# Swapped halves of keys and queries copied on ScalarE, bias rows of the prompt scores on 32 rows of the array, own forget product in four column groups

## The chip, the cores and the metric

The kernel runs on all 8 cores of one Trainium2 chip, one program with its own data on each core and no exchange between them. The time is device microseconds of the slowest core. Before the change it was 501.25 us, the median of 3 runs (500.72 to 502.49).

## The reference

One inference step of a two-layer decoder trunk, for a prompt of 1024 tokens and for 8 samples of 4 new tokens each with 4096 cached tokens. All numbers are float32. Layer 0 projects the normed tokens once, and splits the columns over forgetting-attention heads (q, k, v, a forget value and a gate) and retention heads (q, k with a rotary phase, v and a gate). Layer 1 is a gated MLP that mixes positions inside chunks of 128. The parts that the change touches:

```python
def rope(x, pos):                      # retention queries and keys, 64 wide, halves of 32
    ...
    x1, x2 = xf[..., :half], xf[..., half:]
    return jnp.concatenate([x1 * cos - x2 * sin, x1 * sin + x2 * cos], axis=-1).astype(x.dtype)
...
    logf = jax.nn.log_sigmoid((ff + b_f).astype(F32))      # ff: 8 forget columns of the projection
...
        s = jnp.einsum('bqhd,bkhd->bhqk', qi, k, preferred_element_type=F32) * FOX_SCALE
        s = s + ci[..., :, None] - c[:, :, None, :]        # c: running sum of logf
        s = jnp.where(kpos[None, :] <= qpos[:, None], s, -jnp.inf)
        p = jax.nn.softmax(s, axis=-1).astype(v.dtype)
```

## The kernel before

Each core owns one prompt chunk of 128 tokens and one sample of 4 tokens; these 132 tokens are its "own" columns (`NO`). Features lie along the 128 partitions, own tokens along the free axis. The seven other chunks are projected on each core again as far as its attention needs them, in split products: an operand is cut into a high and a low part in a format that TensorE takes in one pass (`F32R`), and three products are added. Plain float32 products take two passes.

The order on each engine is written out by hand: `build` chains three stages, `project`, `attend` and `finish`, and each has one function per engine (TensorE, SP for transfers, GpSimd, ScalarE, VectorE). Engines meet only in semaphores. PSUM has eight banks; `Banks.open` (L62) waits until the earlier use of a bank was read, `single` (L202) hands out banks 0 and 1 in turn (or 0 to 3), so a product waits for the reader of the product two before it.

**Own forget product** (L521 to L525). Eight products of 128 rows and 8 columns (the heads) with 132 own tokens, added up in bank 6. VectorE copies the sum out (L941), adds the bias and begins the log-sigmoid. Ahead of it on TensorE stand the forget products of the other chunks (L516, L517), whose end starts SP's reload of the prompt, seven transfers of 512 KB (L605). ScalarE (L735) and VectorE (L955) cut these in two; in the same order ScalarE takes the four query products (`fq`, L653), which TensorE makes right behind the own forget product. The state products `g_t` (L538 to L540) need all seven, from 180 us on.

**Prompt scores** (`scores`, L258). For two heads at a time: the causal mask, four query-key products on 64 rows for each head (two heads side by side on rows 0 to 63 and 64 to 127), then the bias of the keys: `sel` picks a head's row out of `bias` (L276). `bias` holds, in rows 0 to 7 and again in 64 to 71, the high part of the 8 heads' biases for 1024 keys, and in rows 32 to 39 and 96 to 103 the low part; the other rows are zero. One bias product on 64 rows for 512 keys takes both parts. VectorE fills the rows with four operations (L972 to L978). The first pair of heads is scored inside the `g_t` products (L558), the other three in the loop of `attend`.

**Attention loop** (`attend`, c = 0 to 3). TensorE does, for two heads each time, own projections and state products, the transposes of the probabilities (L1085) and the weighting of the values (L1098); VectorE finds the greatest score (L1531), ScalarE does the exponentials (L1448) and the scaling (L1455). The last projections in the loop are the retention queries `rq` and two gate tiles `rg`.

**Rotation and own scores** (L1170 to L1250). A rotated query or key is x cos + partner sin, where the partner is x with the halves of each 64 features swapped and the upper half negated. TensorE makes the partner as a product with a 128 x 128 permutation (`partner`, L1181, banks 6 and 2). VectorE then has four operations for the keys and six for the queries (`turn`, L1623 to L1645), behind the forget sums of the cached tokens (L1609 to L1615) and ahead of the bias sums of the new tokens (L1647). Between the partners TensorE transposes the values (`turn_values`, L1190; for the new tokens in banks 4 and 5, which held the transposed forget values and the sums that VectorE reads at L1609 and L1612), then transposes cached keys (`turn_past`, L1135), makes a gate tile, transposes the decayed keys (L1218), scores cached keys (`score_past`, L1148), makes the own scores in two halves with a gate tile between (L1231), the scores of the new tokens (L1236), and the state products (L1246).

**Transfers.** SP issues them in the order of the text. In `attend` the constants of the retention part (14 of them, L1376) follow the weights `G_RV + 1`; GpSimd gathers the cached pages, the keys from the end of the attention loop on. From 357 us on SP loads 1 MB weights into four slots, each when TensorE has done with the slot's last use.

Of the kernel before, what the change touches and what calls it, by code (L numbers as in the profile page):

```python
# [7 lines left out]
F32 = mybir.dt.float32  # L8
F32R = mybir.dt.float32r
I32 = mybir.dt.int32  # L10
ALU = mybir.AluOpType
# [4 lines left out]
P = 128  # L16
# [37 lines left out]
CONSTANTS = 14  # L54
# [82 lines left out]
def build(nc, a):  # L137
    S = nc.alloc_semaphore
    with ExitStack() as whole:
# [118 lines left out]
        def scores(pe, c):  # L258
# [72 lines left out]
def project(nc, a, S, tensors, e):  # L331
# [5 lines left out]
    with ExitStack() as ctx:  # L337
# [68 lines left out]
        k_dec_ready, bias_ready = S("k_dec_ready"), S("bias_ready")  # L406
        qk_squared, fq_ready, fk_ready = S("qk_squared"), S("fox_q_ready"), S("fox_k_ready")
# [4 lines left out]
        def tensor(pe):  # L412
# [148 lines left out]
        def sync(sp):  # L561
# [48 lines left out]
            e.store(sp, "o_logf", log_f[:, NPT:SEQ + DL])  # L610
            e.load_weights(sp, G_RV)
# [176 lines left out]
        def vector(dve):  # L788
# [152 lines left out]
            dve.tensor_copy(log_f[:, NPT:], banks.one("ff_own", NO)[0:H, :]).then_inc(banks.free("ff_own"), 1)  # L941
            banks.wait_read(dve, "ff_own")
            dve_steps.wait(dve)
            dve_steps.did(dve.tensor_scalar(log_f, log_f, b_ff[:], None, ALU.add))
# [3 lines left out]
            for j in range(NP):  # L948
# [45 lines left out]
            dve.tensor_copy(e.k_new[:], fk_t[:, :, P:NO]).then_inc(fk_ready, 1)  # L994

# [14 lines left out]
def attend(nc, a, S, tensors, e):  # L1010
# [4 lines left out]
    with ExitStack() as ctx:  # L1015
# [33 lines left out]
        perm, mean_of = sb("perm", [P, P]), sb("mean_of", [P, P])  # L1049
# [16 lines left out]
        q_ready, k_ready = S("ret_q_ready"), S("ret_k_ready")  # L1066
        centred, o_squared, o_root, o_taken = S("o_centred"), S("o_squared"), S("o_root_ready"), S("o_taken")
# [8 lines left out]
        def tensor(pe):  # L1076
# [101 lines left out]
            for i in range(4):  # L1178
                banks.wait_read(pe, ("rq", (G_RQ, i)))

            def partner(name, src, b):  # L1181
                use = ("partner", name)
                banks.open(pe, use, b)
                flat = src[:].rearrange("p c t -> p (c t)")
                for half in range(2):
                    mm = pe.matmul(banks.one(use, 2 * BANK)[:, BANK * half:BANK * half + 2 * NO], perm[:],
                                   flat[:, 2 * NO * half:2 * NO * half + 2 * NO], start=True, stop=True)
                mm.then_inc(banks.full(use), 1)

# [34 lines left out]
            for half in range(2):  # L1224
                if half == 1:
                    own(G_RG + 1, "rg", 0)
# [6 lines left out]
                mm.then_inc(banks.full(use), 1)  # L1233
            out = e.single(pe, "scores_new")
# [3 lines left out]
            mm.then_inc(banks.full("scores_new"), 1)  # L1238

# [128 lines left out]
        def sync(sp):  # L1368
            constants = ((perm, "c_perm"), (cos_t, "c_cos_t"), (sin_t, "c_sin_t"),
# [64 lines left out]
        def scalar(act):  # L1434
# [31 lines left out]

            gate(G_RG, 0, rg_t)
# [54 lines left out]
        def vector(dve):  # L1522
# [40 lines left out]

            greatest(0)
# [5 lines left out]
            for c in range(HP):  # L1570
# [8 lines left out]
                take_between(4 * c + 2)  # L1579
                take_output(c)  # L1580
# [26 lines left out]

            banks.wait_written(dve, "f_new")
# [9 lines left out]

            dve.wait_ge(const_landed, 16 * CONSTANTS)
            cos_ = cos_t[:].unsqueeze(1).broadcast_to([P, HP, NO])  # L1620
            sin_ = sin_t[:].unsqueeze(1).unsqueeze(1).broadcast_to([P, 2, 2, NO])

            def turn(name, dst, src):  # L1623
                use = ("partner", name)
                banks.wait_written(dve, use)
                dve.tensor_tensor(dst[:].rearrange("p (b c) t -> p b c t", b=2),
                                  banks.one(use, 2 * BANK).rearrange("p (b c) -> p b c", b=2)[:, :, 0:2 * NO].rearrange(
                                      "p b (c t) -> p b c t", c=2), sin_, ALU.mult).then_inc(banks.free(use), 1)
                dve_steps.did(dve.tensor_tensor(src[:], src[:], cos_, ALU.mult))
                dve_steps.wait(dve)  # L1630
                banks.wait_read(dve, use)

            turn("k", k_rot, e.rk_t)
# [503 lines left out]
```

## Time and profile before

| | |
|---|---|
| Profiled execution | 500.04 us |
| Span of the slowest core (core 6) | 497.7 us |
| Spans of the eight cores | 493.7 to 497.7 us |
| TensorE busy | 484.1 us (97%) |
| TensorE weight loads busy | 430.2 us (86%) |
| VectorE busy | 249.3 us (50%) |
| ScalarE busy | 150.8 us (30%) |
| GpSimd busy | 20.9 us (4%) |
| HBM read, written | 90.07 MB, 1.64 MB |

The profile is one execution of the program; times are counted from the first instruction of a core. In it PE is TensorE, PEld its weight loader, DVE VectorE, ACT ScalarE, POOL GpSimd, SP the engine that issues transfers. A line such as L276 is a line of the kernel; one that a helper records stands for all its callers. A row of a timeline merges neighbours of one line, so its length runs from the first start to the last end; TensorE's ends are modelled, and lie some 0.15 us behind the start of what follows. In brackets stands the idle time before an operation and what ended it.

### The profile page before, as it was taken

How to read it: one execution, taken by the hardware profiler on the slowest of the kernel's cores; microseconds unless marked ns; L12 is line 12 of the kernel's file. 1: busy time of each engine (PE TensorE's matmuls, PEld its weight loads, DVE VectorE, ACT ScalarE, POOL GpSimd, SP SyncE). 2: the span in 40 equal slices, each digit the busy share in tenths (PEclk: the TensorE clock that was granted, in tenths of full speed). 3: DMA queues.
4: the chain of work that ended last, by engine and by line, in shares of the span. 5: the costliest groups of instructions: out<-in, count | busy, mean ns of one | idle time of the engine just before them, and what ended most of it. 6: DMA issues, size and time to landing. Idle time of an engine off the chain costs nothing.

```text
span 497.7 us, 8921 instructions; the slowest of 8 cores (493.7 to 497.7 us)
## 1 busy us (share of the span) xinstructions
PE 484.1 (97%) x3795; PEld 430.2 (86%) x3795; DVE 249.3 (50%) x454; ACT 150.8 (30%) x257; POOL 20.9 (4%) x28
## 2 busy tenths in 40 slices
PE   3999999999999999999999989999999999999997
PEld 3988888888887988878898978886899999999997
DVE  3788775428235578723464463358224146744200
ACT  3733140032122495123334131354014114412100
POOL 0000000000000000004000420120000000000000
PEclk9999999999999999999999998999999999999999
DMA  8938032005000835009916899976997989857881
GB/s 214 330 120 218 6 101 91 1 1 167 3 1 1 227 116 168 24 0 272 283 62 209 260 309 341 305 267 215 297 308 234 278 296 297 278 226 248 278 304 63
DMA packets 20030, 92.28 MB, mean 185 GB/s; under 512 B 4072, under 2 KB 6256, under 8 KB 11544
## 3 DMA queue, kind: packets, MB, share of 16 engines
q1 hardware_dynamic: 17352, 74.67, 47.5%
q0 software_dynamic: 2352, 16.91, 10.6%
q8 instruction: 30, 0.49, 0.4%
q10 hardware_dynamic: 288, 0.14, 0.1%
q14 instruction: 8, 0.07, 0.1%
HBM read 90.07 MB, written 1.64 MB: 184 GB/s over the span
## 4 chain that ended last, share of the span: by engine, by line
PE 93%; DVE 3%; ACT 2%; DMA 1%; issue 0%; another core or an unknown queue 0%; ACTq 0%; DVEq 0%
PE psum L223 38%; PE psum L436 8%; PE psum L438 8%; PE psum L437 8%; PE psum L1144 3%; PE psum L538 2%; PE psum L540 2%; PE psum L539 2%; PE psum L471 2%; PE psum L1160 2%; PE psum L270 2%; PE psum L1109 1%; PE psum L1098 1%; PE psum L1085 1%; PE psum L1338 1%; DMA k_dec<-x_own_t 1%
## 5 line engine op out<-in xcount | busy, mean ns | idle before, releaser
L223 PE MATMUL psum<-h,weights 128*128 128x132 f32 x768 | 87.4, 276 | 0.0
L223 PEld LDWEIGHTS psum<-h,weights 128*128 128x128 f32 x768 | 86.9, 190 | 0.0
L223 PE MATMUL psum<-h_own,weights 128*128 128x132 f32 x576 | 69.2, 278 | 0.2 <-ACT v_all L705 0.2
L223 PEld LDWEIGHTS psum<-h_own,weights 128*128 128x128 f32 x576 | 66.4, 190 | 2.5 <-issue 1.8
L436 PE MATMUL psum<-w_high,h_high 128*128 128x512 f32 x168 | 68.1, 406 | 0.0
L438 PE MATMUL psum<-w_high,h_low 128*128 128x512 f32 x168 | 66.4, 395 | 0.0
L437 PE MATMUL psum<-w_low,h_high 128*128 128x512 f32 x112 | 44.4, 397 | 0.0
L438 PEld LDWEIGHTS psum<-w_high,h_low 128*128 128x128 f32 x168 | 31.8, 189 | 7.3
L436 PEld LDWEIGHTS psum<-w_high,h_high 128*128 128x128 f32 x168 | 31.7, 188 | 6.8
L1942 DVE TENSOR_TENSOR normed<-psum,rs 128x132 f32<-128x132 f32 x48 | 14.2, 295 | 43.0 <-PE psum L223 41.0
L223 PE MATMUL psum<-m,weights 128*128 128x132 f32 x256 | 29.0, 276 | 0.0
L223 PEld LDWEIGHTS psum<-m,weights 128*128 128x128 f32 x256 | 28.9, 190 | 0.0
L437 PEld LDWEIGHTS psum<-w_low,h_high 128*128 128x128 f32 x112 | 21.1, 188 | 4.7
L538 PE MATMUL psum<-kd_high,h_high 128*128 128x512 f32 x56 | 22.3, 399 | 0.2 <-DVE h_low L955 0.2
L437 PE MATMUL psum<-w_low_v,h_high 128*128 128x512 f32 x56 | 22.2, 396 | 0.0
L540 PE MATMUL psum<-kd_high,h_low 128*128 128x512 f32 x56 | 21.8, 390 | 0.0
L539 PE MATMUL psum<-kd_low,h_high 128*128 128x512 f32 x56 | 21.8, 389 | 0.0
L662 ACT ACTIVATE w_high<-weights,g_own 128x512 fp32r<-128x512 f32 x24 | 16.2, 716 | 8.3 <-DMA weights<-group 6.9
L471 PE MATMUL psum<-h_own,weights 128*128 128x132 f32 x64 | 10.7, 325 | 7.5 <-DVE h_own L835 7.5
L471 PEld LDWEIGHTS psum<-h_own,weights 128*128 128x128 f32 x64 | 10.5, 236 | 8.1 <-issue 7.5
L1531 DVE TENSOR_REDUCE top<-psum 128x1 f32<-128x1024 f32 x8 | 9.8, 1219 | 15.2 <-PE psum L276 15.2
L819 DVE SCALAR_TENSOR_TENSOR w_low<-weights,g_own,w_high 128x512 fp32r<-128x512 f32 x16 | 11.0, 746 | 11.6 <-ACT w_high L662 11.6
(343 smaller groups left out, 707.6 us busy)
## 6 DMA issues: line engine op xcount, KB each, us to landing
weights<-group SPq DMA_DIRECT2D x50, 1024.0 KB, 6.7
weights<-group SPq DMA_DIRECT2D x5, 768.0 KB, 12.4
x_again<-x_before SPq DMA_DIRECT2D x7, 512.0 KB, 8.6
scratch<-x_before_t SPq DMA_DIRECT2D x6, 512.0 KB, 7.7
weights_apart<-group SPq DMA_DIRECT2D x3, 768.0 KB, 7.7
weights<-group SPq DMA_DIRECT2D x3, 512.0 KB, 10.5
x_own<-x_own_t SPq DMA_DIRECT2D x1, 528.0 KB, 14.7
weights<-group SPq DMA_DIRECT2D x2, 256.0 KB, 4.5
```

Of the source, the lines that this page charges most:

```text
L223: mm = pe.matmul(out[:, 0:NO], w[:, k, P * i:P * i + P], rhs[:, k, :], start=(k == 0), stop=(k == rows - 1))
L436: pe.matmul(banks.one(use), h_high[:, k, tokens], w_high[:, k, :], start=(k == 0), stop=False)
L437: pe.matmul(banks.one(use), h_high[:, k, tokens], w_low[n][:, k, :], start=False, stop=False)
L438: return pe.matmul(banks.one(use), h_low[:, k, tokens], w_high[:, k, :], start=False, stop=(k == KD - 1))
L471: mm = pe.matmul(banks.one(("fv", (G_FV, i)), NO), e.weights(G_FV)[:, k, P * i:P * i + P], h_own[:, k, :], start=(k == 0), stop=(k == KD - 1))
L538: pe.matmul(banks.one(use), x_high[:, j, features], kd_high[:, j, :], start=(j == 0), stop=False)
L539: pe.matmul(banks.one(use), x_high[:, j, features], kd_low[:, j, :], start=False, stop=False)
L540: mm = pe.matmul(banks.one(use), x_low[:, j, features], kd_high[:, j, :], start=False, stop=(j == NP - 1))
L662: act.activation(w_high[:, k, :], e.weights(SPLIT[n])[:, k, :], ACT.Copy, scale=g_own[:, k:k + 1]).then_inc(w_high_ready, 1)
L819: dve.scalar_tensor_tensor(w_low[n][:, k, :], e.weights(SPLIT[n])[:, k, :], g_own[:, k:k + 1], w_high[:, k, :].bitcast(F32), ALU.mult, ALU ...
L1144: mm = pe.transpose(banks.one(use, 2 * BANK)[:, at:at + P], past[j % len(past)][:, f, P * (2 * two + c):P * (2 * two + c) + P], e.ident[:])
L1942: dve.tensor_tensor(normed[(n[0] - 1) % 4][:], banks.one(use, NO), rs1[:], ALU.mult).then_inc(banks.free(use), 1)
```

## The change

Three edits, in one diff.

- The eight own forget products go in turn to rows 0, 32, 64 and 96 of the bank, in four column groups of two products each; VectorE adds the four sums up with three additions.
- `bias` holds high and low part of a head in neighbouring rows (0 to 7 and 8 to 15) and this four times, from rows 0, 32, 64 and 96. A bias product takes 32 rows: rows 32 to 63 (or 96 to 127) for the upper 512 keys, rows 0 to 31 (or 64 to 95) for the lower. The low part is made in rows 32 to 39, and four transfers on SP copy it to the four places, ahead of the weights `G_RV`; rows 32 to 39 get their high part last, on VectorE behind the last key copy.
- The partner products and the permutation go. ScalarE copies each quarter of 32 partitions to the place of its other half, with a sign: the keys in the loop behind heads 2 and 3, after a wait for the retention constants, the queries behind the loop and ahead of the gates. VectorE rotates the keys in the last turn of the loop, ahead of its last output, and the queries right behind the loop, ahead of the forget sums. The second half of the own scores moves behind the scores of the new tokens.

```diff
-CONSTANTS = 14
+CONSTANTS = 13
...
-                    rows = slice(HD * odd, HD * odd + HD)
+                    rows = slice(HD * odd + 32 * half, HD * odd + 32 * half + 32)
                     mm = pe.matmul(banks.one(("s", h), 2 * BANK)[:, cols], sel[rows, h, :], bias[rows, cols],
                                    start=False, stop=True, skip_group_check=True)
...
-                mm = pe.matmul(banks.one("ff_own", NO)[0:H, :], w_ff[:, k, :], h_own[:, k, :], start=(k == 0),
-                               stop=(k == KD - 1))
+                rows = slice(32 * (k % 4), 32 * (k % 4) + H)
+                mm = pe.matmul(banks.one("ff_own", NO)[rows, :], w_ff[:, k, :], h_own[:, k, :], start=(k < 4),
+                               stop=(k >= KD - 4), skip_group_check=True)
...
+            sp.wait_ge(bias_low_ready, 1)
+            for first in (H, 32 + H, HD + H, HD + 32 + H):
+                sp.dma_start(e.bias[first:first + H, :].bitcast(F32), e.bias[32:32 + H, :].bitcast(F32)).then_inc(bias_low_moved, 16)
             e.load_weights(sp, G_RV)
...
-            dve.tensor_copy(log_f[:, NPT:], banks.one("ff_own", NO)[0:H, :]).then_inc(banks.free("ff_own"), 1)
-            banks.wait_read(dve, "ff_own")
+            dve_steps.did(dve.tensor_copy(log_f[:, NPT:], banks.one("ff_own", NO)[0:H, :]))
+            for g in range(1, 4):
+                dve_steps.wait(dve)
+                dve_steps.did(dve.tensor_tensor(log_f[:, NPT:], log_f[:, NPT:], banks.one("ff_own", NO)[32 * g:32 * g + H, :],
+                                                ALU.add))
...
-            dve.tensor_copy(e.bias[HD:HD + H, :], later_f).then_inc(bias_ready, 1)
             dve.wait_ge(bias_ready, 3)
             dve.tensor_tensor(e.bias[32:32 + H, :], later_f, e.bias[0:H, :].bitcast(F32), ALU.subtract).then_inc(
-                bias_ready, 1)
-            dve.wait_ge(bias_ready, 5)
-            dve.tensor_copy(e.bias[HD + 32:HD + 32 + H, :], e.bias[32:32 + H, :].bitcast(F32)).then_inc(bias_ready, 1)
+                bias_low_ready, 1)
+            for first in (HD, HD + 32):
+                dve.tensor_copy(e.bias[first:first + H, :], later_f).then_inc(bias_ready, 1)
...
             dve.tensor_copy(e.k_new[:], fk_t[:, :, P:NO]).then_inc(fk_ready, 1)
+
+            dve.wait_ge(bias_low_moved, 16 * 4)
+            dve.tensor_copy(e.bias[32:32 + H, :], later_f).then_inc(bias_ready, 1)
...
-            banks.wait_read(pe, ("rk_own", (G_RK, 3)))
-            partner("k", e.rk_t, 6)
             turn_values("v_nat", P, slice(0, P))
-            partner("q", rq_t, 2)
             turn_values("v_nat_new", DL, slice(P, NO), 4)
...
+            own_scores(0)
+            own(G_RG + 1, "rg", 0)
             out = e.single(pe, "scores_new")
...
+            own_scores(1)
...
+            def swap_halves(dst, src, ready):
+
+                for first in range(0, P, DK // 2):
+                    other = first ^ (DK // 2)
+                    act.activation(dst[first:first + DK // 2], src[other:other + DK // 2], ACT.Copy,
+                                   scale=-1.0 if first % DK == 0 else 1.0).then_inc(ready, 1)
...
+                if c == 1:
+                    banks.wait_read(act, ("rk_own", (G_RK, 3)))
+                    act.wait_ge(const_landed, 16 * CONSTANTS)
+                    swap_halves(k_rot, e.rk_t, k_partner)
...
+            for i in range(4):
+                banks.wait_read(act, ("rq", (G_RQ, i)))
+            swap_halves(q_rot, rq_t, q_partner)
             gate(G_RG, 0, rg_t)
...
+            def turn(dst, src, ready):
+                dve.wait_ge(ready, 4)
+                dve_steps.did(dve.tensor_tensor(dst[:], dst[:], sin_, ALU.mult))
+                dve_steps.did(dve.tensor_tensor(src[:], src[:], cos_, ALU.mult))
+                dve_steps.wait(dve)
...
+                if c == HP - 1:
+                    dve.wait_ge(const_landed, 16 * CONSTANTS)
+                    turn(k_rot, e.rk_t, k_partner)
+                    dve.tensor_tensor(k_rot[:], k_rot[:], e.rk_t[:], ALU.add).then_inc(k_ready, 1)
+                    dve.wait_ge(k_ready, 1)
+                    dve.tensor_tensor(k_dec[:], k_rot[:], k_decay_t[:], ALU.mult).then_inc(k_ready, 1)
                 take_output(c)
...
+            turn(q_rot, rq_t, q_partner)
...
             banks.wait_written(dve, "f_new")
...
+            take_scores(0)
             banks.wait_written(dve, "scores_new")
...
+            take_scores(1)
```

## Rows read from the trace of the kernel before

**Rows 1.** The spans and mean granted clocks, cores 4 and 6.

```profile
core 4: 497.5 us, clock 1.000
...
core 6: 497.7 us, clock 0.997
```

**Rows 2.** Part 4 of the page: the chain of waits by engine.

```profile
PE 93%; DVE 3%; ACT 2%; DMA 1%; issue 0%; another core or an unknown queue 0%; ACTq 0%; DVEq 0%
```

**Rows 3.** Timeline of TensorE, 160 to 222 us: start, length, engine, operation, idle before.

```profile
163.39 1.97 PE L523 MATMUL psum<-h_own,w_ff 128*8 128x132 f32 x16
165.29 14.67 PE L223 MATMUL psum<-h_own,weights 128*128 128x132 f32 x128
...
184.33 0.47 PE L538 MATMUL psum<-kd_high,h_high 128*128 128x512 f32 x1 [0.20 <-DVE h_low L955]
```

**Rows 4.** Waits of ScalarE on core 4, 160 to 187 us: total, times, longest.

```profile
ACT h_high L735 <- DMA x_again<-x_before: 0.9, 1, 0.9
```

**Rows 5.** Timeline of TensorE and its weight loader, 215.4 to 218.6 us.

```profile
215.03 0.39 PE L539 MATMUL psum<-kd_low,h_high 128*128 128x512 f32 x1
215.25 0.39 PE L540 MATMUL psum<-kd_high,h_low 128*128 128x512 f32 x1
...
217.84 0.19 PEld L276 LDWEIGHTS psum<-bias,sel 64*128 64x128 f32 x2 [0.24 <-issue]
218.40 0.19 PEld L538 LDWEIGHTS psum<-kd_high,h_high 128*128 128x128 f32 x1 [0.36 <-issue]
```

**Rows 6.** Timeline of VectorE, 160 to 222 us.

```profile
196.84 0.69 DVE L978 CAST bias<-bias 8x1024 fp32r<-8x1024 f32 x1
...
207.35 0.17 DVE L994 COPY k_new<-fk_t 128x16 f32<-128x16 f32 x1
```

**Rows 7.** Timeline of SP, the queue of transfers, 222 to 350 us.

```profile
239.08 0.35 SPq L1376 DMA_DIRECT2D fold<-c_fold  x1
```

**Rows 8.** Timeline of ScalarE, 160 to 222 us.

```profile
183.28 0.66 ACT L761 ACTIVATE scratch<-fk_t 128x528 f32<-128x528 f32 x1
```

**Rows 9.** Timeline of TensorE, 222 to 330 us.

```profile
223.32 5.56 PE L223 MATMUL psum<-h_own,weights 128*128 128x132 f32 x48
...
256.76 1.09 PE L1085 MATMUL psum<-ident,probs 128*128 128x128 f32 x8
...
278.47 3.87 PE L223 MATMUL psum<-h_own,weights 128*128 128x132 f32 x32
...
282.61 1.14 PE L1186 MATMUL psum<-rk_t,perm 128*128 128x264 f32 x4
283.58 1.04 PE L1200 MATMUL psum<-ident,rv_t 128*128 128x128 f32 x8
...
288.72 1.09 PE L1144 MATMUL psum<-ident,past 128*128 128x128 f32 x8 [1.19 <-DVE q_rot L1626]
...
292.58 1.06 PE L1218 MATMUL psum<-ident,k_dec_t 128*128 128x128 f32 x8 [0.96 <-DVE new_bias L1647]
...
295.32 1.08 PE L1160 MATMUL psum<-probs,q_new 128*32 128x128 f32 x32
...
301.28 1.09 PE L1246 MATMUL psum<-scratch 128*64 128x128 f32 x16 [0.59 <-DVE sc_new L1661]
```

**Rows 10.** Timeline of TensorE on core 0, 276 to 304 us.

```profile
286.00 2.06 PE L1144 MATMUL psum<-ident,past 128*128 128x128 f32 x16
```

**Rows 11.** Timeline of VectorE, 222 to 330 us.

```profile
274.88 1.23 DVE L1541 COPY turned<-psum 128x1024 f32<-128x1024 f32 x1 [0.58 <-PE psum L1085]
...
290.79 1.44 DVE L1644 TENSOR_TENSOR q_dec<-q_pad,q_decay_t 64x528 f32<-64x528 f32 x2
```

**Rows 12.** Timeline of ScalarE, 222 to 330 us.

```profile
250.50 1.11 ACT L1448 ACTIVATE probs<-psum,neg 128x1024 f32<-128x1024 f32 x1 [6.26 <-DVE neg L1533]
...
272.90 1.28 ACT L1438 ACT_TABLE_LOAD   x1
...
286.51 0.60 ACT L1459 ACTIVATE scratch<-psum 128x512 f32<-128x512 f32 x1 [0.83 <-remote]
```

More of the change, by code:

```diff
@@ L406, in project @@
         k_dec_ready, bias_ready = S("k_dec_ready"), S("bias_ready")
+        bias_low_ready, bias_low_moved = S("bias_low_ready"), S("bias_low_moved")
         qk_squared, fq_ready, fk_ready = S("qk_squared"), S("fox_q_ready"), S("fox_k_ready")
@@ L940, in vector @@
             banks.wait_written(dve, "ff_own")
-            dve.tensor_copy(log_f[:, NPT:], banks.one("ff_own", NO)[0:H, :]).then_inc(banks.free("ff_own"), 1)
-            banks.wait_read(dve, "ff_own")
+            dve_steps.did(dve.tensor_copy(log_f[:, NPT:], banks.one("ff_own", NO)[0:H, :]))
[3 more added lines that the diff above has]
+                                                ALU.add))
             dve_steps.wait(dve)
+            dve.sem_inc(banks.free("ff_own"), 1)
             dve_steps.did(dve.tensor_scalar(log_f, log_f, b_ff[:], None, ALU.add))
@@ L1066, in attend @@
         q_ready, k_ready = S("ret_q_ready"), S("ret_k_ready")
+        k_partner, q_partner = S("k_partner_ready"), S("q_partner_ready")
         centred, o_squared, o_root, o_taken = S("o_centred"), S("o_squared"), S("o_root_ready"), S("o_taken")
@@ L1176, in tensor @@
             pe.matmul(out[:, 0:H], after[:], past_total[:], start=True, stop=True).then_inc(banks.full("later"), 1)
[L1178 to L1188, printed above, removed]
             def turn_values(name, rows, cols, first=None):
@@ L1223, in tensor, with own_scores @@
             pe.wait_ge(q_ready, 2)
-            for half in range(2):
-                if half == 1:
-                    own(G_RG + 1, "rg", 0)
+            def own_scores(half):
                 use = ("scores", half)
@@ L1368, in sync @@
         def sync(sp):
-            constants = ((perm, "c_perm"), (cos_t, "c_cos_t"), (sin_t, "c_sin_t"),
+            constants = ((cos_t, "c_cos_t"), (sin_t, "c_sin_t"),
                          (q_decay_t, "c_q_decay_t"), (k_decay_t, "c_k_decay_t"), (decay_new, "c_decay_new"),
@@ L1562, in take_probs @@
                 take(("p_t", h), turned_both[:, SEQ * (h % 2):SEQ * (h % 2) + SEQ], 2 * BANK)
+            cos_, sin_ = (t[:].unsqueeze(1).broadcast_to([P, HP, NO]) for t in (cos_t, sin_t))
+            def turn(dst, src, ready):
[3 more added lines that the diff above has]
+                dve_steps.wait(dve)
             greatest(0)
@@ L1605, in take_past @@
                     banks.free(use), 1)
+            turn(q_rot, rq_t, q_partner)
+            dve.wait_ge(cleared, 1)
+            halves = (slice(0, DK), slice(DK, 2 * DK))
+            for odd, rows in enumerate(halves):
+                dve_steps.did(dve.tensor_tensor(q_pad[rows, :, odd, :], q_rot[rows], rq_t[rows], ALU.add))
+            dve_steps.wait(dve)
+            for odd, rows in enumerate(halves):
+                dve.tensor_tensor(q_dec[rows, :, odd, :], q_pad[rows, :, odd, :], q_decay_t[rows], ALU.mult).then_inc(
+                    q_ready, 1)
             banks.wait_written(dve, "f_new")
@@ L1617, in vector @@
                                   s_bias_ready, 1)
[L1619 to L1633, printed above, removed]
-            dve.tensor_tensor(k_rot[:], k_rot[:], e.rk_t[:], ALU.add).then_inc(k_ready, 1)
-            dve.wait_ge(k_ready, 1)
-            dve.tensor_tensor(k_dec[:], k_rot[:], k_decay_t[:], ALU.mult).then_inc(k_ready, 1)
-            turn("q", q_rot, rq_t)
-            dve.wait_ge(cleared, 1)
-            halves = (slice(0, DK), slice(DK, 2 * DK))
-            for odd, rows in enumerate(halves):
-                dve_steps.did(dve.tensor_tensor(q_pad[rows, :, odd, :], q_rot[rows], rq_t[rows], ALU.add))
-            dve_steps.wait(dve)
-            for odd, rows in enumerate(halves):
-                dve.tensor_tensor(q_dec[rows, :, odd, :], q_pad[rows, :, odd, :], q_decay_t[rows], ALU.mult).then_inc(
-                    q_ready, 1)
             banks.wait_written(dve, "new_sums")
@@ L1654, in vector, with take_scores @@
             dve.wait_ge(decay_landed, 16)
-            for half in range(2):
+            def take_scores(half):
                 use, heads = ("scores", half), slice(4 * half, 4 * half + 4)
@@ L2036, in constants @@
     out["c_cos_t"], out["c_sin_t"] = np.cos(angle), np.sin(angle)
-    perm = np.zeros((P, P))
-    for r in range(P):
-        if r % DK < half:
-            perm[r + half, r] = -1.0
-        else:
-            perm[r - half, r] = 1.0
-    out["c_perm"] = perm
     head = 2 * np.arange(HP)[None, :] + (row // DK)[:, None]
@@ L2058, in constants @@
         for first in (0, 32, HD, HD + 32):
-            sel[first + h, h] = 1.0
+            sel[first + h, h] = sel[first + H + h, h] = 1.0
     out["c_sel"] = sel
```

2 lines of the change are left out of this document (1 added, 1 removed).

## The prediction

> **What bounds the kernel now.** I read the spans of the cores first: cores 6 and 4 end last, with 497.7 and 497.5 us [rows 1]. Core 6 has a mean granted clock of 0.997, core 4 of 1.000, so the end would stay near 497.5 us if core 6 lost its slow stretch. Then the chain of waits: TensorE carries 93% of it, VectorE 3%, ScalarE 2%, DMA 1% [rows 2]. So the reader should count TensorE time, and ask for each piece taken away whether TensorE only meets the next thing it waits for sooner. Then the timelines of the stretches that the diff touches: the own forget product (163 to 185 us), the prompt scores (215 to 262 us), and the stretch from the last head of the attention loop to the state products (274 to 303 us).
>
> The sum is made against the profiled execution: 500.04 us, of which 497.7 is the span and 2.3 lies around it. The median of the runs, 501.25 us, is 1.2 above it; that difference is carried over unchanged.
>
> **Own forget product in four column groups.** Now its 16 passes (8 products of two) run one behind the other from 163.39 to the next product's start at 165.29: 1.90 us [rows 3]. After, they stand in four groups of 32 columns. The row that shows such groups is the scoring of the cached keys: 32 passes of 128 columns in 1.08 us, 0.034 a pass [rows 9]; 16 passes of 132 columns by it are 0.56. TensorE gains 1.3 here. It doesn't keep all of it: at 184.33 it already waits 0.20 for VectorE's second part of the reloaded prompt [rows 3], which follows ScalarE's copies, and these follow seven loads. The loads are started by the forget products of the earlier tokens, which the change leaves where they are. On core 4 ScalarE already waits 0.9 for one of them [rows 4], so nothing is gained there. On core 6 it waits for none, its copies hang behind the query products, and most of the 1.3 can come. As core 4 is only 0.2 behind core 6, the slowest core gains little: term 0.3 (bounds 0 and 1.3). VectorE's three more additions on 8 rows stand in a stretch in which it goes on to wait for ScalarE; they cost nothing, and without that cover no more than the 1.3 that the product gains.
>
> **Bias on 32 rows.** Four bias products for each pair of heads, four pairs of heads. Now two products on 64 rows each run at a time. The second two take up their weights at 217.84, and the next full-array weights follow at 218.40 [rows 5]: 0.56, which is two passes of 512 columns at 0.22 (the full-array passes start 0.22 apart, at 215.03 and 215.25 [rows 5]) and 0.1 of gap. If all four run together, one 0.22 per pair of heads goes: 0.9 us in all. Against it: where the shape changes from 64 rows to the full array, the new weights are not taken up under the running product, but 0.36 after the weight loader fell idle [rows 5]. By that row a change from 64 to 32 rows has a gap of its own, 0.1 until the array is empty and 0.1 for a load that nothing hides, and the 0.22 is used up. I take 0.1 for all four; bounds -0.8 (the four loads one behind the other as well, 0.2 a pair of heads) and 0.9.
>
> The Trainium skill, TensorE: Matmul & The Clock Gate, section Why this matters for your kernels, gives a factor of 3.07 for four tiles of 32 rows and 512 columns; by that the four would save some 0.15 a pair of heads, 0.6 in all, an estimate from that page. The Trainium skill, TensorEngine Tiling (Array Packing), section Tiling Modes, says that a change of mode drains the array, which speaks against a gain, since the 64-row products stand right before. No row shows a change from 64 to 32 rows; the gap before the full array agrees with the drain.
>
> What the step adds: four small transfers on SP, ahead of a 2 MB weight load. They wait for the low parts, which VectorE has by about 198 (its last bias operation ends at 197.5 [rows 6]), so the load goes out then; TensorE uses it at 223.32 [rows 9], 25 us on. VectorE's last bias copy stands behind the last key copy of 207.35 [rows 6] and waits there for transfers started some 10 us before. It ends near 208.3; the score products begin some 2 us before 217.84 [rows 5], so 7 us of cover are left, and past that each us of a late transfer is paid in full. The page indices behind it are needed by GpSimd only at about 223.
>
> **Halves swapped by ScalarE.** Two partner products go, of keys and of queries, four passes each; the first takes from 282.61 to 283.58 [rows 9]: 1.9 us for both. Three waits change:
> - 1.19 us before 288.72, for the rotated query [rows 9]. It goes, but only the die that ends last has it: core 0 runs the same sixteen transposes through without one [rows 10]. Core 6 has it because finished products are seen late there: ScalarE's copy of the second half of the values starts at 286.51, "remote" [rows 12], though the eight transposes of both halves began at 283.58 and ended 1.04 later [rows 9]. This lateness will meet the next wait (the bias sums of the new tokens need ScalarE's read of the first half). I count 0.2 of the 1.19.
> - 0.96 before 292.58, for a bank that VectorE freed behind ten rotation operations [rows 9]. These move ahead into VectorE's idle time; it goes whole.
> - 0.59 before 301.28 for VectorE's new scores [rows 9]. The new order puts the second half of the own scores, about 1.0, between, so it goes; that half waits for ScalarE's gate instead, about 0.2.
>
> What is late next: VectorE is free at 276.1 [rows 11] and now does the last output (0.3) and ten rotation operations of 0.72 [rows 11] before it reads the transposed forget values, at about 283.7. TensorE without the first partner product wants their bank at about 283.5: 0.3 of new wait, and 0.1 for the second bank. ScalarE's four query copies of 0.66 each (a copy of 528 elements a row took that [rows 8]) start when the last query tile is read, about 274.3, ahead of VectorE's copy at 274.88 [rows 11], and end by 277.0; a table load of 1.28 [rows 12] comes behind them, and the first gate ends near 278.6, where TensorE wants its bank at 278.47 [rows 9]: about 0.1. The four key copies stand in ScalarE's 6.26 us of idle time before 250.50 [rows 12]: nothing, while the constants land in time (the third rival).
>
> Sum of this part: 1.9 + 0.2 + 0.96 + 0.59 - 0.2 - 0.4 - 0.1 = 2.95. Bounds: 1.2 (the new waits held by 1.8 more, as late as that copy starts) and 4.1 (the whole 1.19, no gate wait).
>
> **The sum:** 0.3 + 0.1 + 2.95 = 3.4 us. Behind 303 us the gathers of values and the weight loads into four slots are started by TensorE's own progress and move with it. 500.04 - 3.4 = 496.6; on the median, 501.25 - 3.4 = 497.8 us.
>
> **Rivals.** *All of it comes:* late signals meet no wait, the reloaded prompt is in time on the slowest core, 32-row products overlap: 1.3 + 0.9 + 4.1 = 6.3, time 495.0. For it: core 6 shows 1.3 and 4.1 without a DMA wait. Against: core 4 [rows 4] and the gap in [rows 5].
> *It is given back:* signals stay late on the die that ends last and the swap brings its lower bound, 1.2; the bias products lose 0.8 to drains, the forget product brings nothing: 0.4, time 500.9. For it: the 0.83 and 1.19 of [rows 9, 12] lie on that die. Against: the products taken away are plain TensorE time.
> *Slower, by one mechanism:* the key swap waits on ScalarE for all 13 constants, ahead of the exponentials of heads 4 and 5, which begin at 250.50 [rows 12]. The last constant was issued at 239.08 [rows 7]; its landing is in no row. The swap takes 2.6, two exponentials of 1.11 [rows 12] and a scaling with their sums about 3.6, and head 4's transposes begin at 256.76 [rows 9]; so TensorE feels a landing past about 250.3. A landing 17 us after the issue, at 256, would hold it 5.7 us: 501.25 - 3.4 + 5.7 = 503.5. It decides from a landing at about 255. Against: DMA has 1% of the chain [rows 2].
>
> **How the numbers follow.** A measurement can tell about 0.3%, 1.5 us. Forecast, 497.8 (from 496.2 to 499.7): 0.57. All of it, 495.0 (below 496.2): 0.18. Given back, 500.9 (499.7 to 502.7): 0.18. Slower, 503.5: 0.07. So faster by over 0.3% is the first two, 0.75; within it 0.18; slower 0.07. The range runs from 494.6, a little below the first rival, to 500.9; it leaves out the slower case, a third of the case given back and a twentieth below.
>
> **What would show it.** Forget product: 1.9 becomes 0.5 to 0.6, and the wait near 184 grows to about 0.7 or more. Bias: from the second query-key weights to the next full-array weights no more than 0.1 saved; 0.2 would refute the drain. Partner products: gone, no wait before the second transposes of cached keys, none near 292, a short one before the transposes of the new tokens' values. From the end of the attention loop to the first state product some 3 us less. The prediction is wrong where TensorE waits over 1 us between 240 and 282 us, or waits for weights behind 310 us.

## The result, and the profile of the changed kernel

The changed kernel takes 497.09 us, median of 10 runs, against 501.40 us of the kernel before in as many; the ratio is 0.9909 (95% interval 0.9882 to 0.9935), 4.6 us less (3.3 to 5.9). Forecast were 497.8 us, 3.4 less. One of the ten, 565.5 us, had one die at a mean granted clock of 0.83 to 0.88 and is left out of the ratio. The profiled execution took 496.67 us.

The spans and mean granted clocks of the changed kernel, which stand against [rows 1]:

```profile
core 2: 489.6 us, clock 1.000
core 3: 494.7 us, clock 0.997
core 4: 489.5 us, clock 1.000
core 5: 494.3 us, clock 1.000
core 6: 489.4 us, clock 1.000
core 7: 493.5 us, clock 1.000
```

Three cores end near 489.5, core 3 5.2 us later. Of these 5.2 us, 2.1 stand ahead of everything that the change touches: the own forget product starts at 162.19 on core 4 and at 164.31 on core 3, which in the first 31 us waited 1.7 for weights and 1.6 for the first pieces of the prompt, core 4 for neither. The chain of waits by engine, part 4 of its page (its slowest core, 3), says where to look:

```profile
PE 88%; DMA 4%; ACT 3%; DVE 2%; SPq 2%; issue 0%; ACTq 0%
```

TensorE fell from 93% to 88% of the chain and DMA rose from 1% to 4% [rows 2]. By line, 2% are that first load of the prompt and 2% its reload (`x_again`), so the end now hangs in part on the reload. To see what moved, I cut TensorE's timeline of every core at the same instructions in both kernels. Each number is the difference of two starts:

| stretch on TensorE, us | before | after | moved by |
|---|---|---|---|
| own forget product, to the next product | 1.90 | 0.57 | -1.33 on all cores |
| first query product to the first state product | 14.44 on seven cores, 15.43 on core 4 | 14.44 to 17.60 | 0 to +3.2, core 4 -1.0 |
| scores of two heads, to the next product | 2.92 | 2.89 | -0.03, four times |
| behind the last bias product, to the forget values | 18.74 | 18.97 | +0.23 |
| forget values to the third transposition of cached keys, first die | 19.67 to 19.74 | 16.44 | -3.2 to -3.3 |
| the same, second die | 21.06 to 21.50 | 16.45 to 17.64 | -3.9 to -4.6 |
| from there on, but for stretches at the lower clock | 192.7 to 192.9 | 192.7 to 192.8 | 0 |

**Own forget product.** TensorE's timeline on core 3, 160 to 190 us (start, length, engine, line, operation; idle time before it and what ended that):

```profile
164.31 0.64 PE L525 MATMUL psum<-h_own,w_ff 128*8 128x132 f32 x16
164.87 14.67 PE L223 MATMUL psum<-h_own,weights 128*128 128x132 f32 x128
...
181.73 0.50 PE L540 MATMUL psum<-kd_high,h_high 128*128 128x512 f32 x1 [2.18 <-ACT fg_t L658]
...
183.33 0.63 PE L540 MATMUL psum<-kd_high,h_high 128*128 128x512 f32 x1
```

From 164.31 to 164.87 is 0.56, where [rows 3] have 1.90. But the first state product waits 2.18. The releaser named, ScalarE's copy of the first gate tile, stands on that engine behind its copies of the reloaded prompt; the waits of ScalarE in the same stretch (total, times, longest) name the transfer that these waited for:

```profile
ACT h_high L740 <- DMA x_again<-x_before: 2.2, 2, 2.0
```

It is the wait of [rows 4], then 0.9 on one core. And behind it the state products start 0.43 apart instead of 0.23 (183.33 and the next at 183.76). The busy times of core 3 by stretch, with the granted clock (third number from the end):

```profile
160.00:183.00 23.00, 20.82 (x177) 18.75 (x176) 16.15 (x24) 12.97 (x23) 0.00 (x0) 1.00 0.57 185
183.00:186.50 3.50, 3.50 (x10) 2.73 (x9) 3.17 (x3) 3.48 (x6) 0.00 (x0) 0.51 0.00 0
186.50:200.00 13.50, 13.50 (x61) 11.19 (x60) 9.01 (x11) 8.30 (x10) 0.00 (x0) 1.00 0.02 4
```

Behind the wait the clock was granted at its lower level, 1.2 GHz, until 186.5; the stretch from the first state product to the norms' product took 6.52 us instead of 5.36. The slowest core paid 2.4 for the wait and 1.2 for the clock, and had 1.3 from the product.

**Bias on 32 rows.** The weight loader on core 3, which stands against [rows 5]:

```profile
220.09 0.19 PEld L270 LDWEIGHTS psum<-k_t,fq_turned 64*128 64x128 f32 x2 [0.23 <-issue]
221.05 0.19 PEld L276 LDWEIGHTS psum<-bias,sel 32*128 32x128 f32 x4 [0.76 <-issue]
221.49 0.19 PEld L540 LDWEIGHTS psum<-kd_high,h_high 128*128 128x128 f32 x1 [0.25 <-issue]
```

All four weights are taken up together, but the loader stood idle for 0.76 before them: they were not taken up under the last query-key products.

**Swapped halves.** ScalarE in the attention loop, then TensorE behind it, both core 3:

```profile
247.33 2.64 ACT L1444 ACTIVATE k_rot<-rk_t 32x528 f32<-32x528 f32 x4
253.55 1.12 ACT L1455 ACTIVATE probs<-psum,neg 128x1024 f32<-128x1024 f32 x1 [3.58 <-DVE neg L1547]
```

```profile
281.70 3.87 PE L223 MATMUL psum<-h_own,weights 128*128 128x132 f32 x32 [0.16 <-ACT rg_t L1438]
285.50 0.17 PE L1182 MATMUL psum<-ident,f_new_t 8*4 8x8 f32 x1
285.60 0.39 PE L1188 MATMUL psum<-past_total,after 128*128 128x8 f32 x2
285.84 1.94 PE L1200 MATMUL psum<-ident,rv_t 128*128 128x128 f32 x16
287.71 0.19 PE L1207 MATMUL psum<-f_new,neg_upto 4*4 4x8 f32 x2
287.84 1.97 PE L1156 MATMUL psum<-ident,past 128*128 128x128 f32 x16
...
298.81 1.16 PE L1227 MATMUL psum<-q_pad,k_rot 128*128 128x128 f32 x8
299.90 1.09 PE L1246 MATMUL psum<-scratch 128*64 128x128 f32 x16
```

The key copies begin at once and leave ScalarE idle again for 3.58 us, until VectorE has the next greatest score; the constants had landed. On TensorE the partners are gone, and of the waits of 1.19, 0.96 and 0.59 that core 6 had in [rows 9] none is left, here or on core 6; the gate behind the query copies costs 0.16 in their place. The finished products are still seen late on the second die. The waits of core 5, 284 to 303 us ("remote": the profile names no releaser):

```profile
DVE new_bias L1657 <- remote: 3.9, 1, 3.9
...
PEld psum L1215 <- ACT rg_t L1438: 0.9, 1, 0.9
```

VectorE waits 3.9 us for products that were done. It reads them at 289.96, and TensorE writes their bank again at 290.34: sixteen transposes and a gate tile stand between, so most of the lateness is covered. What is left on core 5 is 1.2 us (17.64 against 16.44): TensorE waits 0.7 for ScalarE's gate, which stands behind ScalarE's own late copies, and the gate tile ahead of it takes 2.25 instead of 1.80, for which no row shows a reason. Cores 4 and 7 keep 0.5 and 0.7, core 6 nothing.

### The profile page after: what moved, and what is told of

Its sections match the earlier page's. It is cut to its first block, busy times and chain, and to the rows that moved or that the text cites. A ratio compares the mean times of both kernels' runs of the same rounds, so it can differ in the third digit from the quotient of the medians.

```text
span 494.7 us, 8919 instructions; the slowest of 8 cores (489.4 to 494.7 us)
## 1 busy us (share of the span) xinstructions
PE 479.7 (97%) x3787; PEld 425.6 (86%) x3787; DVE 250.7 (51%) x458; ACT 156.0 (32%) x265; POOL 21.3 (4%) x28
## 4 chain that ended last, share of the span: by engine, by line
PE 88%; DMA 4%; ACT 3%; DVE 2%; SPq 2%; issue 0%; ACTq 0%
PE psum L223 37%; PE psum L437 7%; PE psum L439 7%; PE psum L438 7%; PE psum L1156 3%; PE psum L540 3%; PE psum L542 3%; PE psum L541 3%; DMA scratch<-x_before_t 2%; DMA x_again<-x_before 2%; PE psum L1172 2%; PE psum L270 2%; PE psum L1121 2%; PE psum L1338 1%; PE psum L1097 1%; PE psum L1110 1%
## 5 line engine op out<-in xcount | busy, mean ns | idle before, releaser
L223 PEld LDWEIGHTS psum<-h_own,weights 128*128 128x128 f32 x576 | 66.4, 190 | 2.5 <-issue 1.2
L472 PEld LDWEIGHTS psum<-h_own,weights 128*128 128x128 f32 x64 | 9.5, 219 | 8.7 <-issue 6.1
```

What stands on the lines that cost most here:

```text
L223: mm = pe.matmul(out[:, 0:NO], w[:, k, P * i:P * i + P], rhs[:, k, :], start=(k == 0), stop=(k == rows - 1))
L472: mm = pe.matmul(banks.one(("fv", (G_FV, i)), NO), e.weights(G_FV)[:, k, P * i:P * i + P], h_own[:, k, :], start=(k == 0), stop=(k == KD - 1))
```

## Experiments

The question behind the result: the forecast was met, but by two errors against each other, or step by step? The theory after the comparison: the swap carries the whole gain; the own forget product gives its 1.33 us back to the reloaded prompt, and on the slow cores more than that; the bias rows are worth 0.1. The rival: each part brings what it takes off TensorE.

**Each part alone.** Three kernels with one part each; the diffs are the parts of the change.

Only the swap:

> The changed kernel with the own forget product and the bias rows put back as they were before; only the halves are swapped by ScalarE. Theory (the swap carries the gain): the stretch from the transposed forget values to the third transposition of cached keys shrinks by 3.2 us on the first die and by 3.9 to 4.6 on the second, of which 0.2 is lost before it to the gate that waits behind the query copies; the time falls by 3.0 to 4.0 us against the kernel before (some 497.4 to 498.4), nearly as much as with the whole change (4.3). Rival (late signals meet the next wait): 1.2 us less, about 500.2. Rival (the own forget product's 1.33 us arrives as well): this kernel stays 1.3 behind the whole change, about 498.4.

Measured: 498.77 against 501.19 us, ratio 0.9951 (0.9911 to 0.9991), 2.5 us less (0.5 to 4.5). The stretch behind the forget values is 16.44 to 16.45 on the first die and 16.8 to 17.6 on the second, the one before it 18.97, as in the whole change. By these stretches the swap does what the theory says on every core; the 2.5 us of the times are less than the 3 to 4 expected, which lie in part within the interval. In its profile the reloaded prompt was waited for on three cores (0.9, 1.5 and 1.9 us), with the forget product as before.

Only the column groups:

> The kernel before with only the own forget product in four column groups. Theory (the reloaded prompt takes it back): the product's stretch goes from 1.90 to 0.57 us on every core, the stretch from the first query product to the first state product grows from 14.44 by 0 to 3 us, and on the core that ends last by 0.8 or more; the time falls by 0 to 0.5 us (500.9 to 501.4). Rival (TensorE keeps it): that stretch stays at 14.44 on the late cores and the time falls by 1.3, to 500.1.

Measured: 502.94 us, ratio 1.0044 (1.0013 to 1.0075): slower by 2.2 us (0.7 to 3.8). Neither time came, though the stretches moved as the theory has it. The product's stretch is 0.57 on every core, and the next stretch is 14.44 on four cores and 16.6 to 17.1 on the other four. Core 7, the last one, in TensorE's timeline and by stretch:

```profile
165.15 0.64 PE L524 MATMUL psum<-h_own,w_ff 128*8 128x132 f32 x16
165.72 14.67 PE L223 MATMUL psum<-h_own,weights 128*128 128x132 f32 x128
182.54 0.50 PE L539 MATMUL psum<-kd_high,h_high 128*128 128x512 f32 x1 [2.15 <-ACT fg_t L654]
```

```profile
183.00:184.00 1.00, 1.00 (x6) 0.82 (x5) 1.00 (x2) 1.00 (x3) 0.00 (x0) 1.00 0.00 0
184.00:185.00 1.00, 1.00 (x4) 0.78 (x3) 1.00 (x2) 1.00 (x2) 0.00 (x0) 0.52 0.00 0
185.00:186.00 1.00, 1.00 (x4) 0.81 (x3) 1.00 (x2) 1.00 (x3) 0.00 (x0) 0.50 0.00 0
```

The wait is longer than the 1.33 that the product saved, and the clock falls to its lower level behind it (0.52, 0.50), on three of the four cores that waited. That is how a product made shorter makes the kernel slower: cores 2, 5 and 7 lose 2.0 to 2.5 us each (wait and clock less 1.33), and the time is that of the slowest. In this profile core 7 also began the product 1.8 late (165.15 against 163.39 on the slowest core of before), ahead of the part; the 2.2 us rest on the ten times.

Only the bias rows:

> The kernel before with only the bias products on 32 rows. Theory (a change of the row shape costs what the side-by-side products save): a pair of heads takes 2.89 instead of 2.92 us, four pairs 0.1 us, the time is the same within what can be measured (501.2 to 501.5). Rival (four products side by side): 2.70 a pair, 0.9 us less in all, 500.5. Rival (four weight loads one behind the other): 3.1 a pair, 0.8 us more, 502.2.

Measured: 501.98 us, ratio 1.0023 (0.9994 to 1.0053), the same; a pair of heads 2.89 instead of 2.92 on every core, as the theory has it.

**Does the start of the reload set the wait?** The reload overwrites `h_low`, and waited for all forget products of the earlier tokens. One piece of 1024 columns lies over two feature blocks only, so it can start when these have been read:

```diff
                     mm = pe.matmul(out, w_ff_parts[:, k, :], h_low[:, k, tokens], ...)
+                    if half == 1 and 0 < k < KD - 1:
+                        mm.then_inc(h_low_used, 1)
...
-            banks.wait_written(sp, ("ff", 1))
             for j in range(NP):
+                if j < NP - 1:
+                    sp.wait_ge(h_low_used, j + 1)
+                else:
+                    banks.wait_written(sp, ("ff", 1))
                 sp.dma_start(x_again[:, j, :], ...)
```

> The changed kernel; each piece of the reloaded prompt now starts when the last forget products that read the memory it overwrites are done, one feature block after the other, so that the first starts some 1.9 us sooner and the last at the same time as now. Theory (the reload's start sets the wait): the stretch from the first query product to the first state product falls from 14.4 to 17.6 us to 14.4 to 15.8, the wait for the reloaded prompt by 1.3 to 1.9 on the cores that have it, and the time by 0.7 to 1.5 us against the changed kernel: about 495.9. Rival (the loads are held by the other transfers under way, the first weights of the gate above all, and land when these are done): the stretch and the time stay, 497.1.

Measured: 494.69 us, ratio 0.9863 (0.9818 to 0.9909). The stretch is 14.44 on all eight cores; no wait is left. The loads take about as long from issue to landing (medians of the cores 7.2 to 10.8 us in the changed kernel, 6.2 to 11.8 in the second run below); they start 2.1 us sooner against the own forget product, on every core. Once more:

> The changed kernel with the earlier reload once more, on the chip of this set. Theory: 494.7 again, against 497.1 to 497.3 of the changed kernel in two sets; no wait for the reloaded prompt on any core. If it comes out at 496 to 497, the four runs of the first time were lucky ones.

Measured: 493.84 us, ratio 0.9855 (0.9833 to 0.9877). TensorE on core 4, its slowest, and SP's issue of the seven loads:

```profile
164.76 0.64 PE L528 MATMUL psum<-h_own,w_ff 128*8 128x132 f32 x16
165.33 14.67 PE L223 MATMUL psum<-h_own,weights 128*128 128x132 f32 x128
...
179.77 0.50 PE L543 MATMUL psum<-kd_high,h_high 128*128 128x512 f32 x1
```

```profile
161.89 4.54 SPq L613 DMA_DIRECT2D x_again<-x_before  x7
```

The same issue in the changed kernel, core 3, where the product starts at 164.31:

```profile
163.53 4.75 SPq L607 DMA_DIRECT2D x_again<-x_before  x7
```

No idle time stands ahead of the state product, where the changed kernel had 2.18. The changed kernel itself, on another chip:

> The changed kernel once more, on the chip of this set, so that the kernels with a part undone stand beside it. If its gain of 4.3 us holds here, about 497.0; wait for the reloaded prompt of 0 to 3 us as in its first profile. If the earlier reload gained only by the chip it ran on, it comes out at 494.7 as that one did.

Measured: 497.32 us, ratio 0.9907 (0.9869 to 0.9946), with waits of 2.1 to 3.2 on four cores. Both runs above were on one chip and this one on another, so it does not rule the chip out by its time, as the expectation has it. Two things speak against the chip: on this one too no core waits with the earlier reload (two versions below), and each ratio is to the kernel before on the same chip. By the ratios (0.9909 and 0.9907 less 0.9863 and 0.9855) the late reload cost the changed kernel some 2.2 to 2.7 us; the intervals partly overlap.

**What the groups are worth when the reload is in time.** The earlier reload with the forget product as before, then the earlier reload in the kernel before, with the groups and without:

> The changed kernel with the earlier reload, but the own forget product as it was before, its passes one behind the other. Theory (once the reload is in time, TensorE keeps what the column groups save): the stretch of the product is 1.90 instead of 0.57 us, the next one 14.44 on every core as with the groups, and the time 1.3 above the earlier reload with the groups (494.7): 496.0. Rival (the groups are worth nothing, the reload alone was the gain): 494.7.

Measured: 495.99 us, 14.44 on all cores: 1.3 above the 494.69 of the same kernel with the groups, which was on the other chip. By the ratios, 0.9890 against 0.9863 and 0.9855, it is 1.4 to 1.8; the 1.33 of the product fits, but the interval (0.9822 to 0.9958) is too wide to show it by the times.

> The kernel before with the own forget product in four column groups and the earlier reload; the swap and the bias rows as before. Theory (the groups made the kernel slower alone, 502.9 against 501.2, because the reload came later than TensorE and the granted clock fell behind the wait): the product's stretch is 0.57, the next one 14.44 on every core, TensorE's clock doesn't fall there, and the time is 1.3 below that of the kernel before, about 500. Rival (the slowdown of the groups has another cause, their order of the sum on VectorE or the clock by itself): it stays above 501.2, near 502.9.

Measured: 499.11 against 500.67 us, ratio 0.9966 (0.9931 to 1.0002). The stretch is 14.44 on every core and the clock stays up there. The groups that cost 2.2 us alone come out 1.7 us below the kernel before (-0.1 to 3.5 less), and the two intervals (up to 1.0002 here, from 1.0013 alone) don't overlap: the late reload was what made the groups slow. That they gain is not shown by the times alone.

> The kernel before with only the earlier reload. Theory (before the change the reload is late by 0 to 1 us on a core now and then): 0 to 0.7 us below the kernel before, 500.5 to 501.2, so that most of what the earlier reload brings the changed kernel (some 2.4 us) is the wait that the column groups opened. Rival (the earlier reload gains by itself): 2 us or more below, 499 or less.

Measured: 500.27 us, ratio 0.9984 (0.9969 to 0.9999), 0.8 us less, a little over what was expected, and 1.2 above the same with the groups. So the earlier reload by itself is worth little, and the groups by themselves less than nothing; together with the swap and the bias rows they bring 1.4 to 1.5% (ratios 0.9863 and 0.9855).

All profiles together: in 24 cores with the old reload and no groups (before, the swap alone, the bias alone) five wait there, for 0.5 to 1.9 us; in 32 with the old reload and groups, 21 wait, up to 3.2; in 56 with the earlier reload, none. Of the 32, 13 wait 2.1 us or more, and on eight of these the clock falls right behind the wait; on the other 19 it doesn't.

**Where the 32 rows lose.** The changed kernel with the four bias products of a pair made twice:

```diff
-            for half in (1, 0):
+            for again, half in ((0, 1), (0, 0), (1, 1), (1, 0)):
...
-                    if half == 0:
+                    if again and half == 0:
```

> The changed kernel with all four bias products of a pair of heads made a second time, on the same rows (so the bias is counted twice). Theory (the four run side by side, and what they save is lost at the change of the row shape): the second set takes one pass, 0.22 us, and a pair of heads 2.89 + 0.22 = 3.11. Rival (products on 32 rows don't run side by side, or two at a time only): 0.44 to 0.88 more a pair, 3.33 to 3.77.

Measured in one profile: 3.12 a pair on every core, 0.23 more. Its weight loader, core 0:

```profile
263.85 0.19 PEld L270 LDWEIGHTS psum<-k_t,fq_turned 64*128 64x128 f32 x2 [0.23 <-issue]
264.80 0.30 PEld L276 LDWEIGHTS psum<-bias,sel 32*128 32x128 f32 x8 [0.76 <-issue]
265.47 0.41 PEld L223 LDWEIGHTS psum<-h_own,weights 128*128 128x128 f32 x3 [0.36 <-issue]
```

The second four cost one pass of 512 columns: they do run side by side, and their weights are loaded under the first four. The first four cost 0.1 until the array is empty and 0.1 for a load that nothing hides, once a pair. With the earlier reload, the bias rows put back:

> The changed kernel with the earlier reload and the bias rows as before. Theory (the 32 rows are worth 0.03 us a pair of heads): 2.92 a pair and 0.1 us above the earlier reload with the 32 rows, 494.8, the same within what can be measured; SP has four transfers less ahead of the weights, which nothing waited for. Rival (the 32 rows cost elsewhere, as the 0.2% of the bias rows alone could mean): 0.5 to 1 us below, 494.

Measured: 493.87 us (ratio 0.9864, 0.9840 to 0.9889) against 493.84: no difference, and nothing lost elsewhere.

**A try at the 0.23.** The gate's wait behind the query copies, with the earlier reload in place:

```diff
-            swap_halves(q_rot, rq_t, q_partner)
             gate(G_RG, 0, rg_t)
+            swap_halves(q_rot, rq_t, q_partner)
```

> The changed kernel with the earlier reload, and ScalarE takes the first gate tile ahead of the four query copies. Theory (the 0.2 us between the last bias products and the forget values is the gate standing behind the copies): that stretch goes from 18.97 back to 18.74 us on every core, nothing is late behind it, and the time is 0.2 below that of the earlier reload alone (494.7): about 494.5. Rival (the query copies, now 0.7 to 2 us later, make VectorE's rotation and its read of the forget values late): the stretch from the forget values to the third transposition of cached keys grows by 0.5 to 1.5 on the cores, 495.0 to 496.

Measured: 496.84 us, ratio 0.9904 (0.9876 to 0.9933), by the ratios 2.1 to 2.5 above the earlier reload alone; the rival holds, beyond its bounds. The stretch before the forget values is back at 18.74, and the next one grew from 16.45 to 18.47, and to 20.0 and more on four cores where the clock fell behind the wait. ScalarE, VectorE and TensorE on core 7:

```profile
277.18 1.28 ACT L1444 ACT_TABLE_LOAD   x1 [3.87 <-PE psum L223]
278.47 0.28 ACT L1444 ACTIVATE rg_t<-psum 128x132 f32<-128x132 f32 x1
278.78 2.64 ACT L1450 ACTIVATE q_rot<-rq_t 32x528 f32<-32x528 f32 x4
```

```profile
281.45 0.71 DVE L1588 TENSOR_TENSOR q_rot<-q_rot,sin_t 128x528 f32<-128x528 f32 x1 [1.99 <-ACT q_rot L1450]
```

```profile
285.96 1.62 PE L1206 MATMUL psum<-ident,rv_t 128*4 128x128 f32 x8 [1.85 <-DVE f_new L1652]
```

The gate waits 3.87 for its product and brings its table load of 1.28 ahead of the copies; these start late, VectorE waits 1.99, and TensorE 1.85 for the bank of the forget values. The order of the change is the better one.

## Why the prediction came out, point by point

The total came out within its range in part by luck. On the slowest core, 3, the forget product's term was -2.2 (1.33 less 2.41 for the wait and 1.16 for the clock) where 0.3 was forecast; what made up for it, by the stretches, were late signals that cost less than counted, and stretches at the lower clock that went, which the sum had at nothing.

**Own forget product, forecast 0.3 (0 to 1.3).** The 1.33 off TensorE came as worked out, and so did the growth of the wait. The term was mis-sized, and its lower bound wrong: alone it cost 2.2 us, and in the changed kernel the reload that it laid bare cost more than it gave. The failing step is "As core 4 is only 0.2 behind core 6, the slowest core gains little". It took the landings of one execution for fixed. In the trace of before, the third of the seven loads lands 6.2 to 10.4 us after the first was issued; the cores whose landing is above 9.4 wait, and core 0, at 9.3, had 0.1 to spare. With the product 1.33 shorter that limit is 8.1, and in the changed kernel cores 0, 1, 3, 5, 6 and 7 land at 8.3 to 11.3; each wait there is its landing less 8.1, to 0.1 us. Only one core waited in the profile I read [rows 4], three in that of the swap alone. Nor did I price what may follow a wait of 2 us, the clock at its lower level, though core 6 had such a stretch [rows 1].

**Bias rows, forecast 0.1 (-0.8 to 0.9).** 0.03 a pair, 0.1 in all, and for the reason given. The Trainium skill, TensorEngine Tiling (Array Packing), section Tiling Modes, says that a change of mode drains the array; the trace agrees: the loader's idle time of 0.76 ahead of the first four, none ahead of the second. The Trainium skill, TensorE: Matmul & The Clock Gate, section Why this matters for your kernels, gives a factor of 3.07 for four tiles on 32 rows; here a set behind one of its own shape takes 0.23 us for four products where one pass of 512 columns takes 0.22, so at least that much is reached there. This kernel has four products to a change of shape, which leaves 0.03 us a pair.

**Swap, forecast 2.95 (1.2 to 4.1).** On the first die 3.25 less 0.23, 3.0: the partners' 1.9, 0.96 and 0.59 gone, the gate tile ahead of the second half of the own scores 0.2, as in the sum. Three terms were off, and partly cancel. The 1.19 for late signals, of which I counted 0.2: the second die gained 0.6 to 1.4 us more than the first (3.9 to 4.6 against 3.25). "This lateness will meet the next wait" was true on three of its four cores and mis-sized: against the first die's stretch the lateness cost 1.4 to 1.8 us before, and 0.5, 1.2 and 0.7 are left on cores 4, 5 and 7, none on core 6. The wait came at the transposes of the decayed keys, where the forecast had none (near 292): 0.4 to 0.7 for ScalarE's gate on those three. The 0.4 for the banks of the forget values: nothing, since VectorE reads them 0.7 us after their transposition (286.23 against 285.50) and TensorE wants the bank only about 1.3 after it. The 0.1 for the first gate: 0.23.

**What wasn't in the sum.** In the profile of before, three of eight cores had a stretch at the lower clock between 290 and 318 us, each costing some 1.4 to 1.8 us; in five profiles of kernels without the swap there are ten in 40 cores, in the eight with the swap in its order two in 64. That they follow the waits that the swap removed is argued from this count, not shown by a run.

**The rivals.** "All of it comes" (495.0) was not met by the changed kernel but by the version with the earlier reload, 494.7 and 493.8, without the bias rows' part. "It is given back" had the wrong place: with its late signals the second die still kept 3.6 us or more of the swap (3.9 to 4.6 less 0.23), and it was the reload that gave back. "Slower", by constants late for the key swap: the copies run at 247.33 without a wait. TensorE waits for nothing over 0.2 us between 240 and 282 us, and for no weights behind 310, as the forecast required.

What stays open: by their own times the three parts sum to about 0.9 us more than before, the whole is 4.6 less. Each interval is 1.5 to 2 us wide to either side and the slowest of eight cores doesn't add up, but that is not shown to be all of it. Part of the spread lies ahead of all three parts: the own forget product starts between 161.9 and 166.8 us on the 112 profiled cores. Why the loads of some cores take 10 to 11 us to the third piece and those of others 6 to 8 wasn't tried either.

## What to carry to other kernels

Before shortening work in front of a step that is fed by a transfer, read the spare time of that transfer on every core, in more than one execution: here it was less than the 1.33 us saved on four of eight cores, and the saving turned into a wait, and on some cores the wait into a lower clock. Start such a transfer from the last reader of the piece it overwrites, not from the last reader of the whole buffer. A chain from TensorE through VectorE back to TensorE is worth breaking for its waits as much as for its products: here 1.55 us of waits on every core against 1.9 of products.

## What the runs showed of the hardware

A wait of TensorE of 2.1 to 3.2 us in front of the state products was followed by the lower clock level on eight of 13 cores, which cost 1.2 us there; what sets the other five apart, no row shows. The die on which finished products are seen late is not always the second: in the repeated run of the changed kernel the stretch behind the forget values is 16.44 to 17.62 on the first die and 16.45 on all cores of the second. Four products on 32 rows start within 0.01 us of each other, and a second set costs 0.23 us for all four.
